# Forgetting attention with one set of scores: row maxima taken from the key-major scores in SBUF

**Trace summary.** How to read it: one execution, slowest core, us unless ns; L and a number is a source line. 1 busy time by engine, 2 the same in 40 slices (tenths; PEclk the granted TensorE clock), 3 DMA queues, 4 the chain that set the end, 5 groups by cost and what they waited for, 6 DMA issues and landing times.

```text
span 3080.8 us, 39957 instructions
## 1 busy us (share of the span) xinstructions
PE 2926.8 (95%) x13902; PEld 2264.0 (73%) x13902; DVE 1767.1 (57%) x2298; ACT 1079.1 (35%) x1413; POOL 1340.1 (43%) x1654
## 2 busy tenths in 40 slices
PE   5999999989999999999899999998999999998997
PEld 3688888857778778877688887776666666666775
DVE  6689899985465216554733232644555665557454
ACT  5334445432211000002432321324555555665332
POOL 2344445447645434447333335773121211213675
PEclk8999999999999999999999999999999999999999
DMA  7512222165311221114311113233322211221423
GB/s 299 169 62 66 65 65 78 65 209 169 114 42 47 102 105 38 55 44 143 103 35 34 35 34 135 83 89 111 55 55 49 50 39 44 49 49 33 146 77 115
DMA packets 113328, 258.56 MB, mean 84 GB/s; under 512 B 24640, under 2 KB 38032, under 8 KB 112416
## 3 DMA queue, kind: packets, MB, share of 16 engines
q1 hardware_dynamic: 83456, 189.43, 21.3%
q10 hardware_dynamic: 29728, 67.22, 6.0%
HBM read 223.98 MB, written 32.64 MB: 83 GB/s over the span
## 4 chain that ended last, share of the span: by engine, by line
PE 72%; DVE 9%; ACT 7%; POOL 6%; issue 3%; DMA 2%; DVEq 0%; POOLq 0%; SPq 0%; ACTq 0%
PE ps L711 19%; PE ps L713 19%; PE ps L712 18%; POOL t_wl L620 4%; PE ps L1272 2%; POOL t_wh L615 1%; DVE ps L2218 1%; PE ps L1289 1%; PE ps L1085 1%; PE ps L1083 1%; PE ps L1084 1%; DVE t_pr L2693 1%; ACT t_pr L1945 1%; PE ps L1155 1%; PE ps L805 1%
## 5 line engine op out<-in xcount | busy, mean ns | idle before, releaser
L711 PE MATMUL ps<-t_h_hi,t_wh 128*128 128x512 f32 x2464 | 1008.9, 409 | 42.9 <-DVE t_h_lo L2331 6.4
L615 POOL CAST t_wh<-t_wst 128x1024 fp32r<-128x1024 f32 (+2 forms) x306 | 305.8, 999 | 1580.0 <-PE ps L713 1465.1
L713 PE MATMUL ps<-t_h_hi,t_wl 128*128 128x512 f32 x2464 | 979.5, 398 | 0.0
L712 PE MATMUL ps<-t_h_lo,t_wh 128*128 128x512 f32 x2464 | 977.7, 397 | 0.0
L620 POOL TENSOR_TENSOR t_wl<-t_wst,t_wh 128x256 fp32r<-128x256 f32 (+2 forms) x1224 | 940.3, 799 | 24.5
L711 PEld LDWEIGHTS ps<-t_h_hi,t_wh 128*128 128x128 f32 x2464 | 465.9, 189 | 196.5 <-issue 60.5
L713 PEld LDWEIGHTS ps<-t_h_hi,t_wl 128*128 128x128 f32 x2464 | 465.5, 189 | 113.3
L712 PEld LDWEIGHTS ps<-t_h_lo,t_wh 128*128 128x128 f32 x2464 | 466.8, 189 | 108.2 <-issue 5.9
L2218 DVE SCALAR_TENSOR_TENSOR ps<-t_upad,t_vec,ps 128x1024 f32<-128x1024 f32 x224 | 275.5, 1285 | 7.1 <-DVE ps L2212 0.9
L711 PE MATMUL ps<-t_y_hi,t_wh 128*128 128x512 f32 x512 | 206.0, 402 | 9.5 <-POOLq L623 8.5
L712 PE MATMUL ps<-t_y_lo,t_wh 128*128 128x512 f32 x512 | 203.1, 397 | 0.0
(11 more groups left out here) (361 smaller groups left out, 4280.6 us busy)
## 6 DMA issues: line engine op xcount, KB each, us to landing
t_wst<-w_even_in SPq DMA_DIRECT2D x40, 512.0 KB, 3.5
t_wst<-w_ple SPq DMA_DIRECT2D x64, 320.0 KB, 2.9
t_wst<-w_even_out SPq DMA_DIRECT2D x32, 512.0 KB, 3.7
t_wst<-w_fox_in SPq DMA_DIRECT2D x32, 512.0 KB, 3.6
t_modw<-w_mod SPq DMA_DIRECT2D x6, 2048.0 KB, 16.2
t_xr<-x_d ACTq DMA_DIRECT2D x6, 2048.0 KB, 13.0
t_wst<-w_gla_in SPq DMA_DIRECT2D x24, 512.0 KB, 3.7
t_wst<-w_odd_in_a SPq DMA_DIRECT2D x16, 512.0 KB, 3.5
```

The source lines that it names most:

```text
L615: pool.tensor_copy(wh[b][:, 0:w], wst[b][:, 0:w]).then_inc(S("w_high"), 1)
L711: pe.matmul(o, w1, x1, start=start and k == 0, stop=False)
L712: pe.matmul(o, w1, x2, start=False, stop=False)
L713: last = pe.matmul(o, w2, x1, start=False, stop=stop and k == kts - 1)
```

**Old kernel.**

| | us |
|---|---|
| device time, median of 3 | 3085.15 |
| span of the profiled execution | 3080.8 |
| TensorE busy in it | 2926.8 (95%) |
| VectorE busy | 1767.1 (57%) |
| ScalarE busy | 1079.1 (35%) |
| GpSimd busy | 1340.1 (43%) |
| chain that ended last, TensorE's share | 72% |

**Task.**

```python
def fox_attention(q, k, v, log_f):
    # logit[t,s] = q_t.k_s / sqrt(d) + c[t] - c[s], c = cumsum(log f)
    ...
        logits = (jnp.einsum('bhqd,bhkd->bhqk', qb, k).astype(jnp.float32) * scale
                  + cb[..., :, None] - c[..., None, :])
        mask = key_pos[None, :] <= q_pos[:, None]
        probs = jax.nn.softmax(jnp.where(mask, logits, -jnp.inf), axis=-1)
        return jnp.einsum('bhqk,bhkd->bhqd', probs.astype(v.dtype), v)

def fox_mixer(h, w_in, b_f, q_gain, k_gain, w_out):
    q, k, v, g, f_logit = jnp.split(h @ w_in, ...)
    log_f = jax.nn.log_sigmoid(f_logit + b_f)
    qh, kh = rms_norm(to_heads(q, 16), q_gain), rms_norm(to_heads(k, 16), k_gain)
    o = fox_attention(qh, kh, to_heads(v, 16), log_f.transpose(0, 2, 1))
    return (o * jax.nn.silu(g)) @ w_out
```

**Modification.** Scores are formed once, key-major. ScalarE copies each unit from PSUM to SBUF and adds the keys' gate sums on the way (`scores_out`, 24 a pair). VectorE keeps a running elementwise maximum over the key blocks of a half of the queries (`keep_max`, 20 a pair); TensorE transposes it (`turn_tops`), VectorE reduces it (`reduce_tops`, 4), TensorE spreads the results over the partitions by a transpose of a broadcast column (`spread_tops`), ScalarE copies them out (`tops_out`, 4), and VectorE subtracts them from the stored scores (`below_max`, 24), after which exponential, high and low part follow as before. The query-major scores, their reductions and the trip through DRAM are gone. q and k have one set of buffers, since the scores of a pair are all stored before q and k of the next are written. Within a pair all three engines have a new hand-set order; pairs no longer overlap but for what is left of the last outputs.

```diff
...
-        def load_c(n):
-
-            at_least("f_max", 24 * n)
-            for hh in range(2):
-                sp.dma_start(negc[hh][:, :], negc_d[bass.ds(2 * n + hh, 1), :].to_broadcast((P, T)))\
-                    .then_inc(S("f_cin"), 16)
...
-        def maxima(n, par, j, like):
-
-            B, (t, lo, hi) = pair_buf[par], MU[j]
-            if j == 0:
-                at_least("f_low", 2 * n + 2)
-            banks_free("M", n, j, like)
-            r = 2 * set_of("M", like, j)
-            a, b = slice(t * P, (t + 1) * P), slice(lo * P, hi * P)
             for hh in range(2):
-                for x, y in (("qh", "kh"), ("qh", "kl"), ("ql", "kh")):
-                    rows = slice(64 * hh, 64 * hh + 64)
-                    last = pe.matmul(bank(r + hh, 0, (hi - lo) * P), B[x][rows, a], B[y][rows, b],
-                                     start=(x + y == "qhkh"), stop=(x == "ql" and hi <= t))
...
+        def unit_free(p, i):
+
+            if i == 0:
+                at_least("f_low", 2 * p + 2)
+                at_least("f_rln", 2 * p + 2)
+            elif i == 1:
+                at_least("f_rln", 2 * p + 1)
+            elif i == 4:
+                at_least("f_mc", 4 * p + 2)
+            elif i == 5:
+                at_least("f_vl", p + 1)
+            else:
+                after_unit(p, i - 2)
+
...
+        def turn_tops(p, c):
+
+            at_least("f_mx", 20 * p + (20 if c else 6))
+            at_least("f_ev", 24 * p + max(EV[i, hh] for i in range(12 if c else 4) for hh in range(2)))
             for hh in range(2):
+                for b in range(4):
+                    most = raw[0][hh] if (c, b) == (0, 0) else top[hh]
+                    last = pe.transpose(bank(2 * TOP_SET + hh, b * P, (b + 1) * P), most[:, b * P:(b + 1) * P], ident)
+            last.then_inc(S("f_mt"), 1)
+
+        def spread_tops(p, c):
+
+            at_least("f_mr", 4 * p + 2 * c + 2)
             for hh in range(2):
+                for b in range(4):
+                    at = 8 * c + 4 * hh + b
+                    last = pe.transpose(bank(2 * TOP_SET + hh, b * P, (b + 1) * P),
+                                        nm[:, at:at + 1].to_broadcast((P, P)), ident)
+            last.then_inc(S("f_mb"), 1)
...
+        def window(p, more=True):
+            n = p + 1
+            scores(p, 0, 1)
+            step(p, 3, (0, 1))
+            scores(p, 2, 3)
+            step(p, 3, (2,))
+            turn_values(p)
+            turn_tops(p, 0)
+            step(p, 3, (3, 4))
+            spread_tops(p, 0)
+            step(p, 3, (5, 6, 7))
+            scores(p, 4, 5)
+            values(p, 0)
+            if more:
+                step(n, 0, (0, 1))
+            scores(p, 6, 7)
+            if more:
+                step(n, 0, (2, 3))
+            scores(p, 8, 9)
+            if more:
+                step(n, 0, (4, 5))
+            scores(p, 10, 11)
+            values(p, 1)
+            if more:
+                step(n, 0, (6, 7))
+            turn_tops(p, 1)
+            values(p, 2)
+            values(p, 3)
+            if more:
+                step(n, 1, (0,))
+            if not more:
+                early_out(0, (0,))
+            spread_tops(p, 1)
+            if more:
+                norms(n, 0)
+                step(n, 1, (1, 2, 3, 4, 5, 6))
+            if not more:
+                early_out(0, (1, 2, 3, 4, 5, 6,))
+            values(p, 8)
+            if more:
+                step(n, 1, (7,))
+            values(p, 9)
+            values(p, 10)
+            if more:
+                step(n, 2, (0, 1, 2))
+            if not more:
+                early_out(0, (7,))
+                early_out(1, (0, 1,))
+            if more:
+                norms(n, 1)
+                step(n, 2, (3,))
+            if not more:
+                early_out(1, (2,))
+            values(p, 11)
+            values(p, 4)
+            if more:
+                step(n, 2, (4,))
+            if not more:
+                early_out(1, (3,))
+            values(p, 5)
+            if more:
+                step(n, 2, (5, 6, 7))
+            if not more:
+                early_out(1, (4, 5,))
+            values(p, 6)
+            values(p, 7)
...
+        def scores_out(p, i, hh):
...
+            act.wait_ge(S("f_st"), 12 * p + i + 1)
+            at_least("f_pv", 12 * (p - 1) + TURN[i] + 1)
+            act.wait_ge(S("f_nk"), p + 1)
+            if i in (0, 4):
+                at_least("f_y", 4 * (p - 1) + (4 if i else 2))
+            A(raw[i][hh][:, 0:n], bank(2 * S_SET[i] + hh, 0, n), ACT.Identity,
+              bias=gates_of[:, 2 * b + hh:2 * b + hh + 1]).then_inc(S("f_ev"), 1)
...
+        def tops_out(p, c, hh):
+
+            act.wait_ge(S("f_mb"), 2 * p + c + 1)
+            if c == 0:
+                act.wait_ge(S("f_vt"), p + 1)
+            else:
+                act.wait_ge(S("f_sub"), 24 * p + max(SUB[i, hh] for i in range(4)))
+            A(top_all(hh), bank(2 * TOP_SET + hh), ACT.Copy).then_inc(S("f_mc"), 1)
+
...
+            weights(p, 6, 0)
+            weights_high(p, 6, 1)
+            weights_high(p, 6, 0)
+            weights_high(p, 7, 1)
+            weights_high(p, 7, 0)
+            if more:
+                next_high(n, 0)
+                next_high(n, 1)
...
-                dve.tensor_tensor_reduce(o, o, negc[hh][:, lo * P:hi * P], -1.0, 3e38 if lo == 0 else nma[hh][:, 0:1],
-                                         ALU.add, ALU.min,
-                                         nm[:, 8 * hh + t:8 * hh + t + 1] if hi == t + 1 else nma[hh][:, 0:1])\
-                    .then_inc(S("f_max"), 1)
...
+        def keep_max(p, i, hh):
 
             c, b, q0, q1 = queries(i)
+            n, t0 = q1 - q0, q0 - c * HALF
+            dve.wait_ge(S("f_ev"), 24 * p + EV[i, hh])
+            if i in (1, 5):
+
+                dve.wait_ge(S("f_ev"), 24 * p + EV[i - 1, hh])
+                at_least("f_mt", 2 * p + c)
+                most = raw[i - 1][hh][:, t0:HALF]
+            else:
+                dve.wait_ge(S("f_mx"), 20 * p + max(m for (u, h_), m in MX.items() if h_ == hh and m < MX[i, hh]))
+                most = top[hh][:, t0:HALF]
+            TT_(top[hh][:, t0:HALF], most, raw[i][hh][:, 0:n], ALU.max).then_inc(S("f_mx"), 1)
+
+        def reduce_tops(p, c, hh):
+
+            dve.wait_ge(S("f_mt"), 2 * p + c + 1)
+            at_least("f_mb", 2 * p + c - 1)
+            dve.tensor_reduce(nm[:, 8 * c + 4 * hh:8 * c + 4 * hh + 4],
+                              bank(2 * TOP_SET + hh).rearrange("p (b k) -> p b k", b=4), mybir.AxisListType.X, ALU.max)\
+                .then_inc(S("f_mr"), 1)
+
+        def below_max(p, i, hh):
...
+            TT_(raw[i][hh][:, 0:n], raw[i][hh][:, 0:n], top_all(hh)[:, t0:HALF], ALU.subtract).then_inc(S("f_sub"), 1)
...
```

More of the change, by code:

```diff
@@ L146, in build @@
     dec = sb("dec", 16, sm + 896)
[L147 to L150, removed]
+    gates_of = sb("gates_of", 16, sm + 960)
     gq = sb("gq", 1, sm + 1216)
@@ L319, in build @@
     osq = sb("osq", 2048, MISC)
[L321 to L326, removed]
+    PB = {nm_: sb(nm_, T, R1 + (48 + 4 * n) * KB, F32R) for n, nm_ in enumerate(["qh", "ql", "kh", "kl"])}
+    PB |= {nm_ + "_f": sb(nm_ + "_f", T, R1 + (48 + 4 * n) * KB) for n, nm_ in enumerate(["qh", "ql", "kh", "kl"])}
     vz = sb("vz", 3072, R1, F32R)
@@ L346, in build @@
     yf = sb("yf", 8192, R1 + 16 * KB)
[L347 to L351, removed]
     fz = [sb(f"fz{i}", T, MISC + (32 + 4 * i) * KB) for i in range(4)]
-    negm_d = nc.dram_tensor("negm_d", [4, HALF], F32, kind="Internal").ap()
-    MU = [(t, lo, min(lo + 4, t + 1)) for t in range(8) for lo in range(0, t + 1, 4)]
     SU = [(c, b) for c in range(2) for b in range(4 * c + 4)]
     NU = 12
-    assert len(MU) == len(SU) == NU
+    assert len(SU) == NU
     def queries(i):
@@ L364, in queries @@
         return c, b, max(c * HALF, b * P), (c + 1) * HALF
[L368 to L407, removed]
+    VU = [0, 1, 2, 3, 8, 9, 10, 11, 4, 5, 6, 7]
+    TURN = {i: s for s, i in enumerate(VU)}
+    raw, low, at = [], [], MISC
+    for i in range(NU):
+        n = queries(i)[3] - queries(i)[2]
+        raw.append([sb(f"raw{i}_{hh}", n, at + 4 * n * hh) for hh in range(2)])
+        low.append([sb(f"low{i}_{hh}", n, at + 4 * n * hh, F32R) for hh in range(2)])
+        at += 8 * n
@@ new lines, in build, with top_all, share_of, numbered @@
+    assert at == MISC + 36 * KB
+    pth = [sb(f"pth{i}", HALF, MISC + (36 + 2 * i) * KB, F32R) for i in range(4)]
+    top = [sb(f"top{hh}", HALF, MISC + (44 + 2 * hh) * KB) for hh in range(2)]
+    def top_all(hh):
+        return v_f[:, hh * HALF:(hh + 1) * HALF]
+    def share_of(c):
+        return raw[4 * c][0]
+    S_SET = [1, 0, 1, 0, 1, 0, 1, 0, 1, 0, 1, 0]
+    TOP_SET, TURN_SET, N_SET = 1, 0, (0, 1)
+    def numbered(*order):
+        return {x: n + 1 for n, x in enumerate(order)}
```

(353 more changed lines are left out.)

320 lines of the change are left out of this document (90 added, 230 removed).

**Predicted.** TensorE was taken to set the pace (busy 86.6 of 90 us a pair). Seven pairs gaining 7 us each, 49 us, less 7 us in the last pair gave 42: 3085 becomes 3043 us, range 3022 to 3075.

**After the run.** Run time went down by 3.6%.

The changed kernel takes 2973.13 us (median of 4 runs, 2969.37 to 2975.48) against 3084.95 us of the kernel before: ratio 0.9638, 95% interval 0.9627 to 0.965. The profiled execution has a span of 2970.9 us, 109.9 us less than before.

What follows compares the result with a forecast made beforehand.

Steps and rivals of the forecast that it cites:

- TensorE's work was forecast to fall by 8.1 us a pair: TensorE in attention: query-major scores and mask removed, 32 transposes a pair added; 8.1 us less a pair, 65 us over eight.
- The price of the pass, 12.3 us: Query-major scores and their mask on TensorE: 69.5 + 16.3 = 85.8 us over seven pairs, 12.3 us a pair, removed.
- The transposes were put at 4.2 us: 32 added TensorE transposes a pair: 4.2 us, from 64 of the same size that took 8.35 us.
- The waits were forecast 1 us a pair longer: TensorE's idle time in attention: 1 us more a pair allowed, leaving 7 us gained in each of seven pairs.
- the feared bottleneck: ScalarE limits each pair's first half, TensorE waits 10 us a pair: 3100 us; chance of slower by over 0.2%: 0.09.
- nearly even as said: VectorE's work: loses 24 fused reductions and 24 adds, gets 20 maxima, 24 subtractions and four reductions; nearly even.
- The last pair was forecast 7 us longer: Last pair's stretch of 70 us: no next projection to hide behind, chain partly bare; 7 us longer.
- 49 - 7: Sum over attention: 7 us gained in each of seven pairs, 49 us, less 7 us for the last pair: 42 us.

**Why the prediction was wrong.**

The direction was right, and so was the bound: TensorE sets the pace, and what it sheds is time. The size was not: 3043 us (range 3022 to 3075) was forecast, a gain of 42 us, and 2973.13 us was measured, 112 us.

**The main cause** of the gain is that TensorE no longer forms the scores a second time, query-major, only for their row maxima. The kernel before with that pass taken out alone (its reductions and its trip through DRAM with it, the maxima constant) took 2974.91 us, ratio 0.9637, as much as the whole gain. A pair fell there from 90.23 to 77.63 us: 9.84 us of the pass and its masks, 1.41 us of cheaper steps beside it, 1.35 us of waits. What the change puts in its place (3.25 us of transposes a pair, a barer last pair) is paid for by cheaper steps and by waits that are gone; that the two times agree is a balance of these terms. Over the whole stage of attention 108.6 us went: 80.0 us of the pass, 34.1 us of cheaper steps of the matmuls that stay and 21.2 us of waits, less 26.7 us for the new transposes.

**TensorE's work was forecast to fall by 8.1 us a pair; it fell by 11.05.** Three terms of it are off. The price of the pass, 12.3 us, was a union of busy times that overlaps with the neighbours; by steps, from one matmul's start to the next one's, it is 9.84, and 11.25 with what its neighbours lost when it alone was taken out. The rows it was read from were, besides, those of the key-major scores: L1289 and L1293 are `scores` in the kernel before, and the query-major pass is L1272 and L1276. The sizes are the same, so the sum hardly suffered, but the label was wrong. The transposes were put at 4.2 us and take 3.25. And one term was missing altogether, put at nothing without a reason: the matmuls that stay, for scores, values, norms and projections, take 4.46 us a pair less. More than half of that is the order: TensorE goes from 128-row to 64-row matmuls 6 times a pair instead of 23 times, at some 0.1 us a change. With the score units set apart again in the changed kernel (12 such visits a pair) it took 2998.63 us, with 2.58 us of steps and 0.85 us of a new wait more in each pair. The other 1.9 us has no run of its own; where the changed kernel had only some projection steps moved, which brought back 4.7 us of waits a pair, its steps grew by 1.4 us too with the visits still at 6, so part of the 1.9 us may go with the waits.

**The waits were forecast 1 us a pair longer; they went from 3.43 us to none.** I followed the new order by the durations of single operations, found it nearly free of gaps, and then still added to the waits of before instead of replacing them. At 4.4 us a pair this step failed by as much as the missing term of 4.46, and these two did most to make the forecast too small. The pass itself had brought part of them (the wait for k, 7.8 us in all). The others went with the order: with the first steps of the k and the v projection set back against their predecessors, the changed kernel took 3019.2 us, the waits for the copies of q and k out of PSUM rose from 1.7 to 18.7 us, and a wait for the squares of k came with 13.5 us.

**ScalarE, the feared bottleneck**, went to 63.0 us busy in a pair of 75.75 us, against 66 of 82 foreseen, and held TensorE up nowhere in the seven pairs ahead of the last. VectorE was nearly even as said (53.0 to 50.3 us).

**The last pair was forecast 7 us longer.** From the turn (the transpose) of its values to the output projection it took 84.6 us where it had been 72.3: 12.3 us more, although 18 projection matmuls fewer lie in it. The chain copy, maximum, turn lies bare there: TensorE's waits went from 10.9 to 21.6 us, the longest of them 6.9 us for the last maximum. So the sign and the reason held. What the forecast had nothing for is the clock: with these waits the granted clock was 0.85 over the stretch, against 0.98 before, and the same 72 matmuls for the values took 17.3 us of steps instead of 15.2. How the 12.3 us divide between waits and clock no run shows.

**Seven pairs were counted, where all eight lose their pass.** The work was said to fall over eight pairs, but 49 - 7 counts seven pairs of gain and one of loss, and leaves out pair 0, whose pass ran ahead of the first turn of the values. There the changed kernel is 25.0 us ahead: 10.4 us are that pass, 4.1 us less waiting, some 7 us only 30 projection matmuls that now come later (estimated from their steps of 0.233 us), and the rest dearer steps before, where the granted clock was 0.94 against 1.00. Added up, the trace shows 95.9 + 25.0 - 12.3 = 108.6 us.

What stays open: how much of the 3.43 us of waits each part of the new order took away, beyond the two kinds that were put back; where the 1.9 us of cheaper steps come from that the visits of the scores do not explain; and what a second pass would cost if its units stood two by two. Issuing each score unit's matmuls twice in the changed kernel cost 9.55 us a pair, but this also broke the side-by-side run of the heads, so it can't tell.

**What to carry to other kernels.**

Where one engine is busy 96% of a stretch, price a removal by the starts of its instructions, with the changes of kind at both ends, and not by a sum of busy times. When a change brings a whole new order, walk it through and take the waits that it has, and do not carry over those of the old one. Short matmuls on part of the rows should stand together: each separate visit costs on top of its own steps.

**What the runs showed of the hardware that was not expected.**

- A change between 128-row and 64-row matmuls costs about 0.1 us at each edge (starts 0.32 to 0.34 us apart instead of 0.23), and a visit with its way back some 0.4 us (0.39 by the starts, 0.43 with its mask where six visits a pair were added).
- Two heads on different halves of the rows run side by side only as far as the order of issue lets them: with three matmuls a head they start within 0.02 us of each other, with six in a row the first two and the last three of a visit run alone, and the others start about half a step apart.
- 32 transposes of 128x128 in fp32 take 3.25 us by their starts, 0.10 us each.
- Waits of TensorE came with a lower granted clock: 1.00 through seven pairs without a wait, 0.57 in the 8 us behind waits of 1.1 and 2.3 us in the last pair, 0.85 over that pair with 21.6 us of waits. In two whole pairs of the kernel before, 3.43 us of waits a pair in short pieces left it at 1.00.
